# A hybrid decoder layer on one core: dense half tiles put between the attention's steps, VectorE's splits put behind the next row block, and the late conditioning rows cut into 64 slices

## The chip, the cores and the metric

The kernel runs on 1 core of one Trainium2 chip. The metric is the device time of one execution in microseconds. The profile holds one execution, in which TensorE (PE), VectorE (DVE), ScalarE (ACT), GpSimd (POOL) and the queue of SyncE (SP) work side by side and wait for each other through semaphores.

## The reference

One layer with two sub-layers, for 512 tokens of width 1024, in float32.

```python
mod = silu(c) @ w_ada + b_ada                      # six rows of 1024
sh1, sc1, g1, sh2, sc2, g2 = split(mod, 6)
h = rmsnorm(x, norm1_g) * (1 + sc1) + sh1
q, k, v, ga, gb, z, xbc, dt = split(h @ w_in)
ya = diff_attention(q, k, v, ...)                  # 8 heads, two softmaxes per head, causal
yb = ssd_mixer(z, xbc, dt, ...)                    # conv, silu, chunked scan, 4 groups of 8 heads, 4 chunks
merged = sigmoid(ga) * (ya @ w_branch_a) + sigmoid(gb) * (yb @ w_branch_b)
x = x + g1 * (merged @ w_out)
h2 = rmsnorm(x, norm2_g) * (1 + sc2) + sh2
x = x + g2 * moe_ffn(h2, ...)                      # 64 experts, top 8, plus a shared expert
```

The first two of the six rows (sh1, sc1) are needed before anything else. The other four (g1, sh2, sc2, g2), called the late rows here, are first needed at the output projection.

## The kernel before

`plan_steps` writes one list of steps, and every engine walks the same list in the same order: TensorE, ScalarE, VectorE and GpSimd each do their own share of a step and then go on to the next, so an engine that waits in a step holds up all its later ones. SyncE streams the weight units of 1 MB through a ring of four buffers.

A dense step is one output tile of 128 x 512. It is a sum over 8 blocks of 128 (4 for the two branch projections), and each block costs three matmuls, since each float32 operand is held as a high and a low part. So a tile of 8 blocks is 24 matmuls, one of a branch is 12. Dense tiles go to PSUM banks 0 and 1 in turn, and ScalarE takes them out. The two parts of a weight unit are made in a "split" step: ScalarE writes the high part (`split_hi`, L1104), VectorE the low part (`split_lo`, L1618). The splits of a set of tiles are placed behind the first tiles of the set before it.

The order of the steps before the experts is:

1. the early rows of `mod`, the normed input `hT`, and the small dt work
2. for each half of the heads (`hf` 0 and 1): 4 tiles each of q, k and v; the norm and rotation of q and k on VectorE (L1748 to L1765); their transposes (`qkT`); the attention itself; and 8 tiles of branch a
3. 8 tiles of the gate `ga`; 2 tiles of `bc` and 4 of `xs` for group 0 of the scan
4. for each of the 4 groups: the small products of the group ("bc"), 4 tiles of `z` with the group's convolutions on VectorE (L1837, L1839), the transposes of the convolved rows ("xs", L1507), then the four chunks with one dense tile of the next group's `bc` and `xs` ahead of each of the first chunks; then the norm and 8 tiles of branch b
5. the merge, the output projection, the second norm, the router, the shared expert, and the loop over 64 experts.

The attention of one half is one step of the list. Inside it each engine runs 21 turns, 4 heads with 4 row blocks each and 5 turns to drain. In turn n TensorE makes the scores of n (L1438, L1441), the transposes of the weights of n-2 (L1458) and the product with v of n-3 (L1466). Scores alternate between banks 4, 5 and banks 0, 1, so scores n wait for the exponentials of n-2. VectorE takes the row maximum (L1795) and multiplies it by -0.125 (L1796), then forms the weights of n-1 (L1779 to L1783); in every fourth turn it also norms the head's rows (`inverse_root`, L1807), for which TensorE then waits at L1451. ScalarE does the exponentials (L1207).

In a chunk of the scan, GpSimd builds `ua` (L1043), one buffer, as soon as the matmuls that read it for the chunk before (L1478, `segments`) are done. TensorE reads it in `segments(ch + 1)`, the last thing of the part of chunk ch.

The late rows take 16 units of 1 MB of `w_ada`. GpSimd loads them into two buffers (`load_mod`, L1029), and it issues the load of unit n+2 only when VectorE has used unit n:

```python
if n >= 2:
    pool.wait_ge(S["mod_used"], late_mods[n - 2]["mod"])
```

VectorE multiplies and adds their rows (`mod_rows`, L1630, L1632, four instructions for each unit), and TensorE adds over the partitions with a matrix of ones into bank 7 (L1347). All this lies between the tiles of branch a (`hf` 1), `ga`, `bc` and `xs`, and TensorE's first step of the scan waits until all eight 512-column pieces are in (`mod_ev` 12).

Of the kernel before, what the change touches and what calls it, by code (L numbers as in the profile page):

```python
# [12 lines left out]

# [75 lines left out]
CONV = (4, 5, 0, 1, 2, 3)  # L89


def plan_steps(w):
# [7 lines left out]
    steps, dense, early, late_mods = [], [], [], []  # L100
# [24 lines left out]
    later = []  # L125

    def mod_unit():
        j, h = next(late)
        u = unit(halves(w["w_ada"], j * 512)[h])
        u.update(late=len(late_mods), mod=9 + len(late_mods), tag=j, half=h)  # L130
        late_mods.append(u)
        item("modu", j, u=u)
        if h:
            later.append([2, "modp", j])
            later.append([3, "modt", j])

    def out_mod(b, o, mod=True):
        out(b, o)
        for x in list(later):
            x[0] -= 1  # L140
            if x[0] == 0:
                item(x[1], x[2])
                later.remove(x)
        if mod:
            mod_unit()
# [6 lines left out]
    late = iter([(j, h) for j in range(4, 12) for h in range(2)])  # L152
    for hf in range(2):
        whole(base("row", ("q", hf), halves(w["w_in"], OQ + hf * 512), 4))
        whole(base("row", ("k", hf), halves(w["w_in"], OK + hf * 512), 4))
        whole(base("row", ("v", hf), halves(w["w_in"], OV + hf * 512), 4))
        item("qkT", hf)
        item("attn", hf)
        if hf:
            item("late_in", 0)  # L160
        for b in range(2):
            x = base("branch", ("a", hf, b), [[(0, 512, 0, 4, cols(w["w_a"], hf * 512, 4, b * 512))]], 4)
            for o in range(4):
                out_mod(x, o, hf and o % 2)
    for b in range(2):
        x = base("col", ("ga", b), halves(w["w_in"], OGA + b * 512), 4)
        for o in range(4):
            out_mod(x, o)
    item("spill", 0)

    xs = lambda g: base("col", ("xs", g), halves(w["w_in"], OX + g * 512), 4)
    bc = lambda g: base("col", ("bc", g), [[(0, 128, 0, 8, cols(w["w_in"], 0, 8, OB + g * NS, NS)),
                                            (128, 256, 0, 8, cols(w["w_in"], 0, 8, OC + g * NS, NS))]], 2, 8)
    conv = lambda g, *qs: [item("conv", g, q=q) for q in qs]
    silu = lambda g, *qs: [item("silu", g, q=q) for q in qs]
    y, x = bc(0), xs(0)
    for o in range(2):
        out_mod(y, o)
    for o in range(4):
        out_mod(x, o, o < 2)  # L180
        if o >= 2:
            conv(0, 2 + o)
            silu(0, 2 + o)
    item("modt", 11)
    for g in range(G4):
# [14 lines left out]
        out(*fill["xs"][0])  # L200
        for p in (0, 1, 2, 3, "last", "norm"):
            part(p)
            for f in fill.get(p, ()):
                out(*f)
            if p in (3, "last"):
                out(x, 2, ui=(p == "last") * 1)
            if p in ("last", "norm"):
                out(x, 3, ui=(p == "norm") * 1)
        for b in range(2):
            x = base("branch", ("b", g, b), [[(0, 512, 0, 4, cols(w["w_b"], g * 512, 4, b * 512))]], 4)  # L210
            for o in range(4):
                out(x, o)
                if g < G4 - 1 and (b, o) in ((0, 1), (0, 3)):
# [34 lines left out]
    order = [dict(kind="split", u=u) for u in dense[0]["u"]]  # L248
    for s in steps:
        order.append(s)  # L250
        order.extend(dict(kind="split", u=u) for u in before.get(id(s), ()))
    for s in order:
        s.setdefault("tag", None)
    return order, units, late_mods, outs[0], {b["tag"]: b["out0"] for b in dense}


def build(nc, x, c, positions, w_ada, b_ada, norm1_g, w_in, q_norm_g, k_norm_g, lambda_qk, subln_g,
# [41 lines left out]
    stat = sb("stat", [P, 5, 32])  # L299
# [53 lines left out]
    q_rows = sb("q_rows", [P, 2, NT, HALF * P])  # L353
    sb.at = work
    ya_hl = sb("ya_hl", [P, HALF, 2, T], F32R)
    v_rows = sb("v_rows", [P, NT, HALF * P])
# [5 lines left out]
    xbc = sb("xbc", [P, 6, T + 3])  # L362
    cv = sb("cv", [P, 6, T])
    b_rows = sb("b_rows", [P, NT, NS])
    cbm = sb("cbm", [P, NT, P])
    ua = sb("ua", [P, GH, P])
    modraw_at = sb.at
# [5 lines left out]

    modraw = nc.alloc_sbuf_tensor_at("modraw", [P, 2, UNIT], F32, offset=modraw_at)
    sb.at = work
# [53 lines left out]
    with ExitStack() as ctx:  # L429
# [35 lines left out]
        def stages_out(s):  # L465
            name = s["tag"][0] if isinstance(s["tag"], tuple) else None
            return name in ("out", "sdn", "ga") or s["tag"] == ("gb", 1) or (
# [5 lines left out]
        x2_at = USED - 2 * NT - NT  # L473

# [516 lines left out]
        def _(pool):  # L991
# [25 lines left out]
            L(sel(out=causal[:], in_=causal[:], compare_op=ALU.is_ge, fill=NEG, base=0, pattern=[[-1, P]],  # L1017
# [6 lines left out]
            def load_mod(u):  # L1024
# [3 lines left out]
                dma = u["dmas"][0]  # L1028
                pool.dma_start(unit_view(modraw[:, n % 2], dma), dma[4]).then_inc(S[f"mod_in{n % 2}"], 16)  # L1029

            for s in steps:
# [32 lines left out]
                if kind_ == "spill":  # L1064
                    pool.wait_ge(S["stage_used"], 16)
# [29 lines left out]
        def _(act_e):  # L1095
# [41 lines left out]
            for s in steps:  # L1137
                kind, tag = s["kind"], s["tag"]
                if kind == "split":
# [18 lines left out]
                elif kind in ("row", "col", "branch"):  # L1158
# [7 lines left out]
                    if name in "qk":  # L1166
                        free(A(q_rows[:, "qk".index(name), o, :], src, ACT.Copy))
                    elif name == "v":
                        free(A(v_rows[:, o, :], src, ACT.Copy))
# [4 lines left out]
                    elif name in ("a", "b", "out", "sdn"):  # L1174
# [22 lines left out]
                elif kind == "attn":  # L1197
                    hf = tag
                    for n in range(4 * HALF + 5):
                        item = hf * 4 * HALF + n  # L1200
                        if n < 4 * HALF:
                            j, qb = n // NT, n % NT
                            w_ = (qb + 1) * P
                            a.wait_ge(S["nmax"], item + 1)
                            wait(a, S["w_ready"], item - 1)
                            for m in range(2):
                                A(probs[:, n % 2, m, 0:w_], psum[:, (4, 0)[n % 2] + m, 0:w_], ACT.Exp,  # L1207
                                  bias=sm[:, n % 8, m:m + 1], scale=0.125,
                                  accum_out=sm[:, n % 8, 2 + m:3 + m]).then_inc(S["p_exp"], 1)
                        if n >= 8 and n % NT == 0:  # L1210
                            j = (n - 8) // NT
                            h = hf * HALF + j
                            a.wait_ge(S["yT_ps"], h + 1)
                            A(ya_hl[:, j, 0, :], bank(2), ACT.Copy, scale=colp[:, 96:97]).then_inc(S["yT_hi"], 1)
                        if 2 <= n <= 4 * HALF + 1:
                            n_ = n - 2
                            qb = n_ % NT
                            a.wait_ge(S["wT_ps"], item - 1)

                            wait(a, S["o_ps"], item - 3)  # L1220
# [765 lines left out]
```

## Time and profile before

| what | value |
|---|---|
| median of 3 runs | 1936.28 us (1935.77 to 1940.3) |
| time of the profiled execution | 1932.19 us |
| span of its instructions | 1930.4 us |
| PE busy | 1606.1 us (83%) |
| DVE busy | 1322.3 us (68%) |
| ACT busy | 934.2 us (48%) |
| POOL busy | 306.1 us (16%) |
| mean granted TensorE clock | 0.915 |

The span is the time from the first to the last instruction, and the profiled execution's own time is 1.8 us more. "Busy" is the time in which an engine had an instruction of its own running. A row of a timeline gives the start, the duration and the instruction, with the idle time of the engine just before it and who ended it in brackets. The granted clock is the share of full speed that TensorE was given: 1.00 is 2.4 GHz and 0.50 is 1.2 GHz.

### The profile page before, as it was taken

The numbers are of one execution on the slowest core, as the hardware profiler recorded it, in microseconds if no ns is written. First come the engines' busy times: TensorE is split into PE (matmuls) and PEld (weight loads), VectorE is DVE, ScalarE is ACT, GpSimd is POOL, SyncE is SP. The second block draws the span as 40 slices with busy tenths as digits, with TensorE's granted clock in tenths as the row PEclk, the third lists the DMA queues.
The fourth block names the chain that finished last, engine by engine and source line by source line (L and its number), as shares of the span: only waits on it lengthen the run. The fifth ranks groups of instructions, "written<-read, shape, count | busy, mean of one in ns | idle before, by whom it ended". The sixth has DMA issues, their size and how long they took to land.

```text
span 1930.4 us, 22703 instructions
## 1 busy us (share of the span) xinstructions
PE 1606.1 (83%) x7242; PEld 1255.4 (65%) x7243; DVE 1322.3 (68%) x1714; ACT 934.2 (48%) x1136; POOL 306.1 (16%) x298
## 2 busy tenths in 40 slices
PE   6697698699999999998974728999999779999950
PEld 1485586477777777775863516787777558877740
DVE  2486557777674775766556657798888448888849
ACT  2325433532234343342322127788888448888830
POOL 1000000011020101101100271222222122222210
PEclk9798899899999999998986869999999889999985
DMA  8021022068212122120431049899999459999948
GB/s 287 28 87 44 1 87 88 1 234 313 88 63 88 66 66 88 46 86 3 164 116 66 1 149 353 315 378 376 354 370 385 175 194 371 368 364 357 345 171 355
DMA packets 103538, 361.43 MB, mean 187 GB/s; under 512 B 19116, under 2 KB 29552, under 8 KB 76432
## 3 DMA queue, kind: packets, MB, share of 16 engines
q1 hardware_dynamic: 71472, 278.41, 38.9%
q0 software_dynamic: 27040, 62.07, 8.8%
q10 hardware_dynamic: 4928, 19.78, 2.6%
q8 instruction: 44, 0.72, 0.1%
q14 instruction: 54, 0.44, 0.1%
HBM read 352.18 MB, written 43.66 MB: 205 GB/s over the span
## 4 chain that ended last, share of the span: by engine, by line
PE 60%; DMA 15%; DVE 14%; ACT 4%; issue 4%; POOL 2%; ACTq 0%; SPq 0%; POOLq 0%; DVEq 0%
PE psum L1311 16%; PE psum L1313 15%; PE psum L1312 15%; DMA rawm<-in_w_exp_up 8%; DMA modraw<-in_w_ada 2%; PE psum L720 2%; POOL slot_table L571 2%; DMA rawm<-in_w_exp_down 2%; DVE ring L879 2%; PE psum L1533 2%; DVE ofin L962 1%; PE psum L1478 1%; PE psum L1466 1%; DVE modacc L1632 1%; PE psum L1438 1%
## 5 line engine op out<-in xcount | busy, mean ns | idle before, releaser
L879 DVE TENSOR_TENSOR ring<-rawm,ring 128x2048 fp32r<-128x2048 f32 x192 | 436.0, 2286 | 39.8 <-ACT ring L807 39.6
L807 ACT ACTIVATE ring<-rawm 128x2048 fp32r<-128x2048 f32 x192 | 368.1, 1918 | 94.5 <-DMA rawm<-in_w_exp_up 41.0
L1311 PE MATMUL psum<-ring,xT 128*128 128x512 f32 x528 | 223.8, 424 | 27.2 <-DVE ring L879 22.4
L1618 DVE TENSOR_TENSOR hl<-raw,hl 128x2048 fp32r<-128x2048 f32 x59 | 135.4, 2296 | 119.1 <-ACT hl L1104 118.5
L1313 PE MATMUL psum<-ring,xT 128*128 128x512 f32 x528 | 211.1, 400 | 0.0
L1312 PE MATMUL psum<-ring,xT 128*128 128x512 f32 x528 | 210.9, 399 | 0.0
L1311 PE MATMUL psum<-hl,hT 128*128 128x512 f32 x416 | 165.4, 398 | 11.2 <-DVE hT L1919 11.2
L666 POOL DMA_INDIRECT y_rows<-yb,row_of x64 | 98.4, 1538 | 439.7 <-ACT yb L851 430.1
L1313 PE MATMUL psum<-hl,hT 128*128 128x512 f32 x416 | 162.9, 392 | 0.0
L1312 PE MATMUL psum<-hl,hT 128*128 128x512 f32 x416 | 162.9, 392 | 0.0
L1311 PE MATMUL psum<-hT,hl 128*128 128x512 f32 x320 | 136.9, 428 | 1.3 <-DVE hl L1618 1.3
L1311 PEld LDWEIGHTS psum<-ring,xT 128*128 128x128 f32 x528 | 102.0, 193 | 54.8 <-DVE ring L879 22.9
L1313 PE MATMUL psum<-hT,hl 128*128 128x512 f32 x320 | 126.4, 395 | 0.0
L1312 PE MATMUL psum<-hT,hl 128*128 128x512 f32 x320 | 126.4, 395 | 0.0
L1313 PEld LDWEIGHTS psum<-ring,xT 128*128 128x128 f32 x528 | 101.7, 193 | 23.6
L1312 PEld LDWEIGHTS psum<-ring,xT 128*128 128x128 f32 x528 | 102.3, 194 | 18.2
L887 DVE TENSOR_TENSOR xT<-psum,xT 128x1024 fp32r<-128x1024 f32 x66 | 80.5, 1220 | 48.9 <-ACT xT L810 47.7
L1104 ACT ACTIVATE hl<-raw 128x2048 fp32r<-128x2048 f32 x59 | 112.5, 1908 | 0.1
L1111 ACT ACTIVATE stage<-psum 128x512 f32<-128x512 f32 x60 | 35.9, 598 | 157.6 <-PE psum L1313 144.8
L1311 PE MATMUL psum<-ring,aT 128*128 128x512 f32 x264 | 105.0, 398 | 4.1 <-DVE aT L891 4.1
L1313 PE MATMUL psum<-ring,aT 128*128 128x512 f32 x264 | 105.2, 398 | 0.0
L720 PE MATMUL psum<-ident,xg 128*128 128x128 f32 x512 | 69.2, 279 | 43.0 <-DMA xg<-h_rows,tok_of 28.5
(374 smaller groups left out, 3078.7 us busy)
## 6 DMA issues: line engine op xcount, KB each, us to landing
rawm<-in_w_exp_gate SPq DMA_DIRECT2D x64, 1024.0 KB, 11.8
rawm<-in_w_exp_up SPq DMA_DIRECT2D x64, 1024.0 KB, 14.7
rawm<-in_w_exp_down SPq DMA_DIRECT2D x64, 1024.0 KB, 9.6
raw<-in_w_in SPq DMA_DIRECT2D x36, 1024.0 KB, 5.1
modraw<-in_w_ada POOLq DMA_DIRECT2D x16, 1024.0 KB, 7.0
ysum<-y_rows ACTq DMA_DIRECT2D x16, 1024.0 KB, 9.1
raw<-in_w_ada SPq DMA_DIRECT2D x8, 1024.0 KB, 9.7
raw<-in_w_branch_b SPq DMA_DIRECT2D x8, 1024.0 KB, 5.1
```

Of the source, the lines that this page charges most:

```text
L571: pool.indirect_dma_start(slot_table, bass.IndirectOffsetOnAxis(ap=addr8i[:, t, k:k + 1], axis=0), tokid[:, t, k:k + 1], None).then_inc(S[ ...
L666: pool.indirect_dma_start(y_rows, bass.IndirectOffsetOnAxis(ap=row_of[:, e * NT:e * NT + 1], axis=0), yb[:, e % 2, :], None, bounds_check= ...
L720: ins = tr(xt_dst(k), src[:, k * P:(k + 1) * P], ident[:])
L807: A(ring[:, slot, 1, :], rawm[slot][:], ACT.Copy).then_inc(S["m_hi2"], 1)
L879: TT(ring[:, slot, 0, :], rawm[slot][:], ring[:, slot, 1, :].bitcast(F32), ALU.subtract).then_inc(S["m_lo2"], 1)
L887: return TT(xT[:, par, :, 1, :], psum[:, 0:2].rearrange("p b (k t) -> p (b k) t", t=P), xT[:, par, :, 0, :].bitcast(F32), ALU.subtract)
L1104: A(hl[:, u["n"] % RING, 1, :], raw[u["n"] % RING][:], ACT.Copy).then_inc(S["hi_done"], 1)
L1311: M(dst, lhs(0), rhs(0), start=first, stop=False)
L1312: M(dst, lhs(0), rhs(1), start=False, stop=False)
L1313: return M(dst, lhs(1), rhs(0), start=False, stop=last)
L1533: ins = M(psum[:, (6, 3)[ch % 2], h * HP:(h + 1) * HP], lm[:, ch % 2, h, :], xdt[:, 0, h * HP:(h + 1) * HP], start=True, stop=True)
L1618: TT(hl[:, slot, 0, :], raw[slot][:], hl[:, slot, 1, :].bitcast(F32), ALU.subtract).then_inc(S["lo_done"], 1)
```

## The change

- **Attention.** The 21 turns become 21 items of the list, and dense half tiles (4 of the 8 blocks, or a whole branch tile) are put between them. The first attention gets q, k and v of the second half of the heads, 24 halves. The second gets 8 tiles of branch a of the first half, 8 halves of `xs` and 2 whole tiles of `bc` of group 0. Scores have banks 4 and 5 alone, so scores n wait for the exponentials of n-1. Within the attention the work on q and k is handed to VectorE one piece per turn (two from turn 16 on), and VectorE's half of a split comes behind its work of the next turn ("lows"). `q_rows` and `v_rows` have a copy for each half of the heads.
- **Small operations.** The factor -0.125 is put into the tables of q, the causal mask is turned to +1e30, and the row maximum becomes a row minimum, which saves L1796; the product with lambda is one instruction instead of two (L1780, L1781).
- **Late rows.** 64 slices of 128 x 512 (256 KB) take the place of 16 units: one after each tile of branch a (second half) and of `ga`; two after each `z` tile; one after each dense tile that stands ahead of a chunk; two more around the norm, and two in branch b. They fill 16 slices ahead of the scans and 16 in each of groups 0 to 2. `modp` is now an ordinary small tile: one matmul pair into bank 0 or 1, taken out by ScalarE into the staging buffers and added by VectorE. The wait for `mod_ev` 12 at the start of the scans is gone.

```diff
+    def mods(count):
+        for j, k in itertools.islice(late, count):
+            u = dict(late=len(late_mods), mod=9 + len(late_mods), tag=j, k=k,
+                     src=w["w_ada"][k * P:(k + 1) * P, j * 512:(j + 1) * 512])
+            late_mods.append(u)
+            item("modu", j, u=u)
...
+    def attention(hf, fills):
+        pending = []
+        for n in range(STEPS):
+            item("attn", hf, n=n)
+            now = 1 if n < 4 * HALF else 2
+            for s in pending[:now]:
+                steps.append(dict(s, lag=True))
+            pending = pending[now:]
+            for b, o, ui in fills.get(n, ()):
+                out(b, o, ui=ui)
+                steps[-1]["lag"] = True
+                if ui != 0:
+                    pending += norm_of(b, o)
+        steps.extend(pending)
...
+    parts = [(b, o, ui) for b in [qkv(n, 1) for n in "qkv"] for o in range(4) for ui in range(2)]
+    attention(0, {n: parts[n:n + 1] if n < STEPS - 3 else parts[2 * n - STEPS + 3:2 * n - STEPS + 5]
+                  for n in range(STEPS)})
...
+    fills = {n: [(a0[n // 4], n % 4, None)] for n in range(8)}
+    fills.update({8 + n: [(x, n // 2, n % 2)] for n in range(8)})
+    fills.update({17: [(y, 0, None)], 19: [(y, 1, None)]})
+    attention(1, fills)
...
         for o in range(4):
             out(z, o)
+            mods(2)
             conv(g, *((0,), (1, 2), (3,), ())[o])
...
         out(*fill["xs"][0])
+        mods(1)
         for p in (0, 1, 2, 3, "last", "norm"):
             part(p)
             for f in fill.get(p, ()):
                 out(*f)
+                mods(1)
...
+                if b == 0 and o < 2:
+                    mods(1)
...
+            if b == 0 and g < G4 - 1:
+                mod_rows(6 + 2 * g)
+                mod_rows(7 + 2 * g)
...
-                pool.dma_start(unit_view(modraw[:, n % 2], dma), dma[4]).then_inc(S[f"mod_in{n % 2}"], 16)
+                pool.dma_start(modraw[:, n % 2], u["src"]).then_inc(S[f"mod_in{n % 2}"], 16)
...
-                            wait(pe, S["p_exp"], 2 * (item - 1))
+                        wait(pe, S["p_exp"], 2 * item)
...
-                        if g == 0:
-                            pe.wait_ge(S["mod_ev"], 12)
```

The waits in `load_mod` are unchanged, with n now counting slices.

## Rows read from the trace of the kernel before

**Rows 1.** Busy time in stretches: start:end, us, PE, PEld, DVE, ACT, POOL, PEclk, DMA share, GB/s
```profile
161.40:226.50 65.10, 42.56 (x232) 30.19 (x233) 43.85 (x155) 35.57 (x131) 0.00 (x0) 0.80 0.00 1
226.50:250.80 24.30, 24.30 (x99) 19.88 (x98) 7.63 (x4) 10.29 (x11) 0.00 (x0) 0.90 0.14 45
250.80:316.20 65.40, 65.40 (x290) 53.97 (x289) 49.28 (x87) 16.20 (x17) 0.00 (x0) 1.00 0.26 86
321.90:387.00 65.10, 42.36 (x232) 30.18 (x233) 43.86 (x155) 35.74 (x132) 0.00 (x0) 0.80 0.00 1
387.00:505.10 118.10, 110.53 (x450) 86.17 (x449) 91.06 (x108) 35.59 (x37) 16.66 (x22) 0.96 0.73 253
613.30:721.50 108.20, 104.25 (x475) 81.74 (x475) 73.00 (x95) 41.36 (x54) 14.64 (x8) 0.98 0.22 69
829.60:946.20 116.60, 103.67 (x428) 79.97 (x427) 66.71 (x88) 42.78 (x53) 11.89 (x7) 0.90 0.17 54
```

**Rows 2.** TensorE's waits in the first attention: us in total, times, longest
```profile
PE psum L1451 <- DVE o_rows L1807: 17.6, 4, 5.4
```

**Rows 3.** VectorE's groups in the first attention: busy us, mean ns, idle before
```profile
L1795 DVE TENSOR_REDUCE sm<-psum 128x2 f32<-128x1024 f32 x4 | 4.9, 1225 | 1.5 <-PE psum L1441 1.4
L1783 DVE SCALAR_TENSOR_TENSOR wgt<-probs,sm 128x512 f32<-128x512 f32 x4 | 3.0, 752 | 0.1
L1807 DVE TENSOR_TENSOR o_rows<-o_rows,stat 128x512 f32<-128x512 f32 x4 | 2.8, 692 | 0.1
L1591 DVE TENSOR_TENSOR stat<-stat 128x4 f32<-128x4 f32 x12 | 1.9, 162 | 0.4
```

**Rows 4.** VectorE's low splits in the tiles of the second q, k and v
```profile
L1618 DVE TENSOR_TENSOR hl<-raw,hl 128x2048 fp32r<-128x2048 f32 x5 | 11.5, 2291 | 1.0 <-ACT hl L1104 0.9
```

**Rows 5.** ScalarE's exponentials of the widest row block, first attention
```profile
L1207 ACT ACTIVATION_READ_ACCUMULATOR probs<-psum,sm 128x1 f32 x32 | 6.3, 196 | 0.0
L1207 ACT ACTIVATE probs<-psum,sm 128x512 f32<-128x512 f32 x8 | 5.4, 682 | 3.7 <-ACT o_sq L1233 1.3 <-issue 1.3 <-DVE sm L1796 1.0
```

**Rows 6.** VectorE's timeline, four multiply-adds of one unit of the late rows
```profile
405.56 3.11 DVE L1632 SCALAR_TENSOR_TENSOR modacc<-modraw,silc,modacc 128x512 f32<-128x512 f32 x4
```

**Rows 7.** Group 1 of the scan, TensorE's timeline: two `segments`
```profile
651.35 1.94 PE L1478 MATMUL psum<-ua,later 128*128 128x512 f32 x4
...
662.07 1.94 PE L1478 MATMUL psum<-ua,later 128*128 128x512 f32 x4
```

**Rows 8.** The same group, ScalarE's timeline: eviction and high split after the filling tile
```profile
658.82 0.60 ACT L1183 ACTIVATE xbc<-psum 128x512 f32<-128x512 f32 x1 [4.46 <-PE psum L1313]
659.31 1.90 ACT L1104 ACTIVATE hl<-raw 128x2048 fp32r<-128x2048 f32 x1
```

**Rows 9.** The same, VectorE's timeline: the low split
```profile
661.25 2.29 DVE L1618 TENSOR_TENSOR hl<-raw,hl 128x2048 fp32r<-128x2048 f32 x1 [1.94 <-ACT hl L1104]
```

**Rows 10.** GpSimd's timeline: a load of the late rows, and `ua` of two chunks
```profile
408.96 0.75 POOL L1029 DMA_DIRECT2D modraw<-in_w_ada  x1 [3.85 <-DVE modacc L1632]
...
618.05 1.90 POOL L1043 TENSOR_TENSOR ua<-upper,aa 128x1024 f32<-128x1024 f32 x1 [45.38 <-PE psum L1478]
...
653.37 2.07 POOL L1043 TENSOR_TENSOR ua<-upper,aa 128x1024 f32<-128x1024 f32 x1 [6.14 <-PE psum L1478]
```

**Rows 11.** TensorE's timeline in the last group: an idle time of 4 us
```profile
876.51 2.06 PE L1528 MATMUL psum<-cv,b_rows 128*128 128x512 f32 x2 [4.07 <-DVE cv L1868]
```

**Rows 12.** Busy time in the stretches behind two idle times, last group (PEclk last but two)
```profile
876.50:887.00 10.50, 10.49 (x27) 6.99 (x28) 5.12 (x6) 1.55 (x2) 3.48 (x2) 0.51 0.01 2
...
900.00:907.00 7.00, 7.00 (x24) 5.80 (x25) 4.57 (x7) 1.45 (x4) 0.00 (x0) 0.53 0.00 0
```

**Rows 13.** Group 1, VectorE's timeline: the last of four convolutions
```profile
637.25 2.33 DVE L1839 SCALAR_TENSOR_TENSOR cv<-xbc,convw,cv 128x512 f32<-128x512 f32 x3
```

**Rows 14.** Group 1, TensorE's timeline: the transposes behind the convolutions
```profile
640.98 1.09 PE L1507 MATMUL psum<-ident,cv 128*128 128x128 f32 x8 [1.21 <-ACT cv L1196]
```

**Rows 15.** DMA issues: KB each, median us from issue to landing
```profile
wr<-in_w_router POOLq DMA_DIRECT2D x1, 256.0 KB, 2.9
```

More of the change, by code:

```diff
@@ L123, in whole, with mod_rows @@
         out(b, *range(b["nout"]))
[L125 to L145, printed above, removed]
+    def mods(count):
[4 more added lines that the diff above has]
+            item("modu", j, u=u)
+    def mod_rows(j):
+        b = dict(kind="modp", tag=("modp", j), u=[], nout=1, out0=outs[0], steps=[])
+        outs[0] += 1
+        rows_of.append(b)
+        out(b, 0)
     for j in range(4):
@@ L151, in plan_steps @@
     item("h", 0)
[L152 to L164, printed above, removed]
+    late = iter([(j, k) for j in range(4, 12) for k in range(KD)])
@@ new lines, in plan_steps @@
+    for n in "qkv":
+        b = qkv(n, 0)
+        for o in range(4):
+            out(b, o)
+            steps.extend(norm_of(b, o))
+    item("qkT", 0)
+    parts = [(b, o, ui) for b in [qkv(n, 1) for n in "qkv"] for o in range(4) for ui in range(2)]
+    attention(0, {n: parts[n:n + 1] if n < STEPS - 3 else parts[2 * n - STEPS + 3:2 * n - STEPS + 5]
+                  for n in range(STEPS)})
+    item("qkT", 1)
+    a0 = [branch_a(0, b) for b in range(2)]
+    x, y = xs(0), bc(0)
+    fills = {n: [(a0[n // 4], n % 4, None)] for n in range(8)}
@@ L165, in plan_steps @@
+    fills.update({8 + n: [(x, n // 2, n % 2)] for n in range(8)})
+    fills.update({17: [(y, 0, None)], 19: [(y, 1, None)]})
+    attention(1, fills)
+    item("late_in", 0)
+    for b in range(2):
+        x = branch_a(1, b)
+        for o in range(4):
+            out(x, o)
+            mods(1)
+    conv = lambda g, *qs: [item("conv", g, q=q) for q in qs]
+    silu = lambda g, *qs: [item("silu", g, q=q) for q in qs]
     for b in range(2):
@@ L167, in plan_steps @@
         for o in range(4):
-            out_mod(x, o)
-    item("spill", 0)
[L171 to L184, printed above, removed]
+            out(x, o)
+            mods(1)
+            if b == 1 and o < 2:
+                conv(0, 4 + o)
+            elif b == 1:
+                silu(0, 2 + o)
+        if b == 0:
+            mod_rows(4)
+    item("spill", 0)
+    mod_rows(5)
     for g in range(G4):
@@ L473, in build @@
         x2_at = USED - 2 * NT - NT
+        spill_at = sum(1 for s in itertools.takewhile(lambda s: s["kind"] != "spill", steps) if stages_out(s))
         def route(v, L):
@@ new lines, in _ @@
+                    n = s["n"]
+                    item = hf * 4 * HALF + n
+                    if n < 4 * HALF:
+                        j, qb = n // NT, n % NT
+                        w_ = (qb + 1) * P
+                        a.wait_ge(S["nmax"], item + 1)
+                        wait(a, S["w_ready"], item - 1)
+                        for m in range(2):
+                            A(probs[:, n % 2, m, 0:w_], psum[:, 4 + m, 0:w_], ACT.Exp,
+                              bias=sm[:, n % 8, m:m + 1], scale=-1.0,
+                              accum_out=sm[:, n % 8, 2 + m:3 + m]).then_inc(S["p_exp"], 1)
@@ new lines, in _ @@
+                    if 3 <= n <= 4 * HALF + 2:
+                        n_ = n - 3
+                        j, qb = n_ // NT, n_ % NT
+                        pe.wait_ge(S["wT_ev"], item - 2)
+                        wait(pe, S["o_ev"], item - 4)
+                        for b in range(qb + 1):
+                            ins = M(psum[:, (7, 3)[n_ % 2], 0:VD], wT[:, n_ % 2, b, :],
+                                    v_rows[hf][:, b, j * VD:(j + 1) * VD], start=(b == 0), stop=(b == qb))
+                        ins.then_inc(S["o_ps"], 1)
@@ L1695, in _ @@
                     continue
-                if kind == "split":
+                if kind == "lo":
                     split_lo(s["u"])
```

351 lines of the change are left out of this document (180 added, 171 removed).

## The prediction

> **What bounds the kernel now.** I read the stretches first [rows 1]. The change touches everything from the first attention (161.4 us) to the end of the scan's third group (829.6 us); the last group only keeps its old work, and the experts start later or sooner by whatever is won or lost ahead of them. In the tiles of q, k and v TensorE is busy all the time at full clock: 65.4 us for 12 tiles of 24 matmuls, so 5.45 us for a tile and 0.227 us for a matmul. In each attention it is busy for only 42.5 of 65.1 us and is granted 0.80 of its clock. 42.5 x 0.80 = 34 us is the attention's matmul work at full clock. Its largest wait is for VectorE's norm of a head's rows, 17.6 us in four pieces [rows 2]. The 118.1 us between the second attention and the scans hold 22 tiles worth 98 us, and 20 us of small matmuls and waits. A scan group takes 108.2 us with TensorE at 0.98 of its clock and hardly idle: here TensorE is the bound, and every wait put into it is paid in full.
>
> **First attention, with q, k and v between its turns.** Before, both cost 65.1 + 65.4 = 130.5 us. TensorE alone would now need 34 + 65.4 = 99.4 us: the lower bound. VectorE had 43.85 us of work in the attention and 49.3 us in the tiles [rows 1]. The change takes out 32 small instructions of about 0.16 us [rows 3], 5.2 us. 38.7 + 49.3 = 88 us, and some 240 instructions with gaps of about 0.03 us [rows 3] make 95. It can't be spread evenly. In turns 0 and 1 there is little for VectorE, so these run at TensorE's pace (2 x 4.3 us). In turns 2 to 18 it has about 92 us, 5.4 us for a turn where TensorE has 4.8. Behind them come a last norm of 3.4 us (13 small instructions and 0.69 us [rows 3]) and TensorE's transposes and last two halves, 6.0 us. That is 110 us. VectorE is at times early and waits for scores, since a turn without a split or a norm is shorter than TensorE's: I add 5 and take 115 us, with 99.4 and 122 as bounds. Gain 15 us (8 to 31).
>
> **Second attention, with branch a, `xs` and `bc`.** Before: 65.1 + 24.3 + 6 x 5.45 = 122 us. TensorE needs 34 + 96 x 0.227 + 32.7 = 88.5 us. VectorE has only 38.7 + 5 splits of 2.29 us [rows 4] = 50 us, so it bounds nothing on the whole, but one wait stays. Behind the scores of the widest block come the minimum (1.23 us), the weights (0.75 us and two small ones) and the norm of 3.4 us, about 5.9 us with the hand-overs [rows 3]. TensorE is at the transposes of that head after 3.9 us, half tile included, so it waits 2.0 us, three times. The new chain from scores to the next scores, 1.23 us and two exponentials of 0.88 us [rows 5] plus hand-overs, 3.3 us, just fits behind what TensorE has to do in the widest turn, and easily in the others. With 6 us of waits, and 3.5 us for the clock and for turns without filling, I take 98 us (90 to 104). Gain 24 us (18 to 32).
>
> **From the second attention to the scans.** 6 tiles have moved away. What stays is 96 x 0.227 + 8 x 5.45 = 65.4 us, two small tiles of 0.45 us, some 2.3 us for the last slice behind the last gate tile (eviction, product, and one multiply-add of 0.78 us [rows 6]), and 2 to 3 us at the start. 71 us against 118.1 - 32.7 = 85.4: gain 14 us (12 to 16). The multiply-adds, 64 x 0.78 = 50 us in all, were on VectorE before as well; 16 of 64 stay here and fit between the tiles.
>
> So the scans start 54 us earlier (38 to 79).
>
> **The slices in the scans.** This is what I think decides. GpSimd walks the same list. At each slice it issues the load of the slice after next, and for that it waits until VectorE has used this one. A slice now stands directly ahead of the parts of chunks 0, 1 and 2, and behind it in GpSimd's queue stands the `ua` of the next chunk, for which `segments` waits on TensorE. Before, nothing stood between: the `ua` for chunk 1 started at 618.05 us, right behind the product that freed the buffer, and was needed at 651.35 us [rows 7, 10]. VectorE in its turn gets to the slice only behind the low split of the filling tile, and this only behind ScalarE's eviction and high split. The chain, all from rows of group 1: ScalarE starts on the filled tile at 658.82 us and is done with the high split at 661.21 us [rows 8]; low split to 663.54 us [rows 9]; slice 0.78 us; GpSimd answers 0.29 us after VectorE is done [rows 6, 10]; the issue costs 0.75 us for a unit of four times as many packets, and I take 0.55; `ua` 1.90 to 2.07 us [rows 10]; about 0.1 us to TensorE. `ua` is there at about 667.2 us, and TensorE needs it at 662.07 us [rows 7]: a wait of 5.1 us. For chunk 1, where the part ahead is shorter, the same sum gives 5.9 us, for chunk 3 5.1 us: 16.1 us in a group, in groups 0, 1 and 2.
>
> Each such wait also costs clock. After 4.07 us of idling TensorE was granted 0.51 in the next 10.5 us, after another idle time 0.53 in 7 us [rows 11, 12]: 5.1 or 3.3 us of work lost. I take 3.4 us a wait (0 to 5.1), since in the attentions, with like pauses, the level came back after mostly 7 us. 10.2 us in a group. The Trainium skill ("TensorE: Matmul & The Clock Gate", section "Why this matters for your kernels") says to leave no idle gaps over about 3 us between bursts of matmuls, or the clock falls to half; the trace agrees at 4.07 us. By it every one of the nine waits would pay, and the change is what makes them.
>
> **The z tiles.** The two slices behind each tile stand ahead of the convolutions, on VectorE, which today runs them back to back and ends them at 639.58 us, TensorE's transposes starting at 640.98 us [rows 13, 14]. Six slices ahead of the last convolution are 4.6 us, of which the transposes see 3.9. TensorE then idles over 5 us: 3.4 more for the clock (0 to 5.1). 7.3 us in a group. The loads are two slices ahead, and 256 KB took 2.9 us [rows 15] where 3.6 us lie between; I count nothing, and 1 us a group for the high end.
>
> **Branch b.** Two small tiles for the late rows, 0.9 us of TensorE, and VectorE, nearly full there, gets two slices and two adds, 3 us; with two staging buffers TensorE waits for some of it. 2.5 us in a group (1 to 4).
>
> In a group 16.1 + 10.2 + 7.3 + 2.5 = 36 us, for three groups 108 us. Without any loss of clock it is 22.5 x 3 = 67; with 5.1 us for every wait it is 45 x 3 = 133. The last group has no slices.
>
> **Sum.** -54 + 108 = +54 us on the profiled execution's 1932.2 us: 1986 us. It stands 0.2% under the median of the runs shown, which I leave within the rounding. The reading can tell apart some 0.3%, 6 us.
>
> **Rivals.**
> - *`ua` does not hold TensorE up.* If the slice were used early (nothing of a split in its way), GpSimd would be free before TensorE arrives. Then only the z tiles and branch b cost, about 10 us a group, 30 in all, and the gain of the attentions stays: 1932 - 54 + 30 = 1908 us, faster. The 6.1 us that `ua` had between request and need [rows 7, 10] speak for it, the order of split and slice against it. It decides if the waits cost under 2 us each with their clock; 0.10.
> - *The attentions gain all that TensorE allows, and the waits in the scans cost no clock.* 1932 - 79 + 67 = 1920 us. Against it: VectorE has as much to do as TensorE in the first attention, and clock was lost after such pauses [rows 12]. Near it, with part of the clock lost, lies no change. 0.10, half of it no slower than now.
> - *VectorE bounds both attentions and the splits that lag behind hold up the tiles,* so that nearly nothing is gained there (15 us), with the full loss in the scans: 1932 - 15 + 108 = 2025 us. It needs the pieces of the norm to fall always on turns with a split. 0.08.
> - My forecast, 0.72, with its own range from 1950 to 2020 us.
>
> The range that leaves out 2 in 10 goes from 1925 to 2028 us. Slower 0.80, within 0.3% 0.05, faster 0.15.
>
> **What the profile after would show.** Nine waits of 5 to 6 us of TensorE for `ua` at the later `segments` of groups 0 to 2, none in group 3; `ua` starting behind a DMA issue and not behind `segments`; each followed by half clock. Groups 0 to 2 of about 144 us, the last of 116. The first attention at 115 us with VectorE over 80% busy, the second at 98 us, TensorE over 85% busy in both. The prediction is wrong if GpSimd gets to `ua` in time, or if the clock stays up behind pauses of 5 us; and in the other direction if scores wait for VectorE in most turns.

## The result, and the profile after

The changed kernel takes 1970.49 us (median of 4 runs, 1969.21 to 1973.65) against 1936.03 us for the kernel before in the same session: a ratio of 1.0191, 95% interval 1.0163 to 1.0219. It is 1.9% slower. The profiled execution took 1969.68 us with a span of 1967.9 us, 37.5 us more than the span before.

The stretches of the changed kernel, to be laid beside [rows 1]: the first attention with q, k and v; the second attention; the tiles up to the scans; the four scan groups. Columns as in [rows 1]:

```profile
160.90:273.00 112.10, 100.46 (x520) 75.82 (x521) 89.23 (x213) 51.12 (x149) 0.00 (x0) 0.97 0.13 41
...
278.40:374.50 96.10, 87.69 (x472) 65.46 (x472) 50.98 (x128) 52.66 (x152) 0.00 (x0) 0.98 0.16 46
374.50:446.60 72.10, 68.60 (x296) 54.57 (x295) 45.03 (x50) 29.78 (x31) 12.24 (x23) 1.00 0.54 179
446.60:587.90 141.30, 116.67 (x479) 88.72 (x478) 87.92 (x107) 42.89 (x56) 22.52 (x26) 0.88 0.30 98
587.90:728.70 140.80, 115.31 (x479) 87.49 (x478) 90.18 (x112) 42.87 (x56) 20.46 (x24) 0.89 0.26 82
728.70:867.30 138.60, 114.58 (x479) 86.98 (x478) 89.84 (x116) 42.80 (x56) 19.38 (x22) 0.90 0.24 80
867.30:983.60 116.30, 103.40 (x428) 79.73 (x427) 66.97 (x88) 42.78 (x53) 11.88 (x7) 0.90 0.16 55
```

The scans start at 446.6 us where they started at 505.1: 58.5 us won. Groups 0 to 2 take 420.7 us together, against 3 x 108.2 = 324.6: 96.1 us lost. The last group, without slices, takes 116.3 against 116.6. -58.5 + 96.1 - 0.3 = +37.3 us, which is the whole difference of the spans within 0.2 us; behind the scans nothing changed its length. Note that TensorE is busy for more time in a lost group (115.3 us against 104.3) while it does hardly more: of the extra 11 us 0.9 are the two small tiles, and nearly all the rest is the lower granted clock, 0.89 where it was 0.98.

TensorE's waits between 88 and 1000 us (total, times, longest):

```profile
PE psum L1526 <- POOL ua L1089: 45.1, 9, 5.4
PE psum L1553 <- ACT cv L1242: 18.0, 4, 5.0
PE psum L1499 <- DVE o_rows L1851: 15.7, 8, 2.5
PE psum L1561 <- DVE z_rows L1935: 10.3, 4, 2.8
PE psum L1357 <- ACT stage L1157: 6.7, 4, 3.0
...
PE psum L1486 <- ACT probs L1253: 3.0, 3, 1.7
PE psum L1394 <- DVE modacc L1670: 2.3, 1, 2.3
```

Nine waits for `ua` of about 5 us each head the list; the kernel before has none in the same range. The wait of the transposes for the convolutions (L1553) is 5.0 us in a group where it was 1.2 [rows 14]. The wait for a staging buffer (L1357 for `stage`), up to 3.0 us, is also new in group 1. The wait for `z_rows` is not: it takes 2.5 us in group 1 of both kernels. The norm's wait in the first attention is 8.5 of the 15.7 us, where it was 17.6 [rows 2].

One of the nine waits, in group 1 (start, us, engine, line), is [rows 7 to 10] once more with the slice in the way:

```profile
645.89 0.60 ACT L1229 ACTIVATE xbc<-psum 128x512 f32<-128x512 f32 x1 [4.93 <-PE psum L1359]
...
646.38 1.90 ACT L1150 ACTIVATE hl<-raw 128x2048 fp32r<-128x2048 f32 x1
...
648.32 2.29 DVE L1658 TENSOR_TENSOR hl<-raw,hl 128x2048 fp32r<-128x2048 f32 x1 [6.10 <-ACT hl L1150]
650.52 0.75 DVE L1670 SCALAR_TENSOR_TENSOR modacc<-modraw,silc,modacc 128x512 f32<-128x512 f32 x1
...
651.57 0.58 POOL L1075 DMA_DIRECT2D modraw<-in_w_ada  x1 [14.51 <-DVE modacc L1670]
...
652.16 1.91 POOL L1089 TENSOR_TENSOR ua<-upper,aa 128x1024 f32<-128x1024 f32 x1
...
654.12 3.78 PE L1526 MATMUL psum<-ua,later 128*128 128x512 f32 x4 [4.83 <-POOL ua L1089]
```

Read it downwards: eviction, high split, low split, slice, and only then GpSimd, which had stood at its load for 14.51 us, issues it and does `ua`. From the eviction's start to TensorE's 8.23 us pass; the prediction had 8.4 (from 658.82 to 667.2 us). And the four matmuls take 3.78 us where they took 1.94 [rows 7]: half the clock, right behind the wait.

The granted clock in three stretches that begin behind a `ua` wait (PEclk last but two):

```profile
654.10:667.10 13.00, 12.74 (x48) 8.62 (x48) 7.33 (x8) 3.42 (x3) 0.96 (x1) 0.85 0.00 1
636.10:646.00 9.90, 9.88 (x29) 6.62 (x30) 3.44 (x3) 1.14 (x2) 0.96 (x1) 0.76 0.00 1
671.70:680.00 8.30, 8.30 (x26) 5.55 (x27) 5.71 (x7) 1.63 (x3) 0.93 (x1) 0.80 0.01 3
```

13.0 x 0.15 = 1.95 us, 9.9 x 0.24 = 2.4 us and 8.3 x 0.20 = 1.7 us of work are lost, where the prediction took 3.4 us. Why it is less shows when the granted clock is read in steps of 0.2 us. The table has these three waits of group 1 and, below them, the two places from which the prediction took its price [rows 11, 12]; "lost" is half of the time that TensorE worked at 0.50:

| kernel | pause of TensorE | granted 0.50 | of that behind the pause | lost |
|---|---|---|---|---|
| changed | 630.75 to 636.12 | 634.0 to 641.0 | 4.9 us | 2.4 us |
| changed | 649.29 to 654.12 | 651.1 to 658.0 | 3.9 us | 1.9 us |
| changed | 666.87 to 671.69 | 668.1 to 675.0 | 3.3 us | 1.7 us |
| before | 872.44 to 876.51 | 876.6 to 886.8 | 10.2 us | 5.1 us |
| before | 896.78 to 899.85 | 900.5 to 907.4 | 6.9 us | 3.5 us |

In the changed kernel the clock falls while TensorE still waits, so a part of the time at half clock costs nothing; in the two places of the kernel before it falls when the pause is over. Behind all nine `ua` waits together TensorE works for 35.0 us at half clock: 17.5 us lost, 1.9 us a wait. So every one of them does cost clock. The Trainium skill ("TensorE: Matmul & The Clock Gate", "Why this matters for your kernels") says to leave no idle gaps over about 3 us between bursts of matmuls, or the clock goes back to half; the trace agrees for these nine. But a pause of 2.52 us, for `z_rows`, had a granted clock of 0.50 behind it as well (695.4 to 699.0 us), and one of 2.98 us, for the staging buffer, had not (1.00 from 714.4 to 719.0 us), so the length of a pause alone does not tell here.

### The profile page after: what moved, and what is told of

Read it like the earlier page. It is cut to its first block, busy times and chain, and to the rows that moved or that the text cites. A ratio compares the mean times of both kernels' runs of the same rounds, so it can differ in the third digit from the quotient of the medians.

```text
span 1967.9 us, 22771 instructions
## 1 busy us (share of the span) xinstructions
PE 1613.8 (82%) x7242; PEld 1249.5 (63%) x7243; DVE 1323.6 (67%) x1655; ACT 940.5 (48%) x1146; POOL 320.0 (16%) x346
## 4 chain that ended last, share of the span: by engine, by line
PE 53%; DVE 17%; DMA 14%; issue 6%; ACT 6%; POOL 3%; ACTq 1%; SPq 0%; POOLq 0%; DVEq 0%
PE psum L1357 14%; PE psum L1358 14%; PE psum L1359 14%; DMA rawm<-in_w_exp_up 6%; DMA rawm<-in_w_exp_down 4%; PE psum L1526 2%; DVE ring L926 2%; DVE cv L1884 2%; ACT hl L1150 2%; POOL slot_table L618 2%; PE psum L767 2%; DVE ofin L1009 1%; ACT ring L854 1%; DVE modacc L1670 1%; DVE hl L1658 1%
## 5 line engine op out<-in xcount | busy, mean ns | idle before, releaser
L1357 PE MATMUL psum<-ring,xT 128*128 128x512 f32 x528 | 223.9, 424 | 26.5 <-DVE ring L926 21.6
L1357 PE MATMUL psum<-hl,hT 128*128 128x512 f32 x416 | 167.9, 404 | 11.2 <-DVE hT L1964 11.2
L1357 PE MATMUL psum<-hT,hl 128*128 128x512 f32 x320 | 140.4, 439 | 0.8 <-DVE hl L1658 0.8
L1357 PEld LDWEIGHTS psum<-ring,xT 128*128 128x128 f32 x528 | 102.3, 194 | 54.5 <-DVE ring L926 21.5
L1358 PE MATMUL psum<-hT,hl 128*128 128x512 f32 x320 | 127.9, 400 | 0.0
L1359 PE MATMUL psum<-hT,hl 128*128 128x512 f32 x320 | 126.7, 396 | 0.0
L1358 PEld LDWEIGHTS psum<-ring,xT 128*128 128x128 f32 x528 | 102.7, 194 | 18.1
L1157 ACT ACTIVATE stage<-psum 128x512 f32<-128x512 f32 x68 | 40.4, 597 | 147.8 <-PE psum L1359 123.1
L1357 PE MATMUL psum<-ring,aT 128*128 128x512 f32 x264 | 104.9, 397 | 4.3 <-DVE aT L938 4.2
```

What stands on the lines that cost most here:

```text
L1157: A(stage[:, n % 2], src, func).then_inc(S["proj_free"], 1)
L1357: M(dst, lhs(0), rhs(0), start=first, stop=False)
L1358: M(dst, lhs(0), rhs(1), start=False, stop=False)
L1359: return M(dst, lhs(1), rhs(0), start=False, stop=last)
```

## The experiments

The edits are to the changed kernel. Ratios are to the kernel before, run beside it; the changed kernel stands at 1.0191, so that 0.001 is 1.93 us.

**e1_ua_first: GpSimd's loads out of the way of `ua`.** The load that belongs to a slice ahead of chunks 0 to 2 is kept back and issued behind that part's `ua` and skip product. Slices, splits and tiles stay where they are.

```
+                    while owed:
+                        load_mod(owed.pop(0))
...
                 if kind_ == "modu" and s["u"]["late"] + 2 < len(late_mods):
-                    load_mod(late_mods[s["u"]["late"] + 2])
+                    if last_part in ("xs", 0, 1):
+                        owed.append(late_mods[s["u"]["late"] + 2])
+                    else:
+                        load_mod(late_mods[s["u"]["late"] + 2])
```

> GpSimd issues the loads of the slices that stand ahead of chunks 0 to 2 only behind the chunk's ua and skip product; all else as in the changed kernel (1970.5 us). If GpSimd's place in line is the cause, the nine waits of 45.1 us for ua go, and with them about 25 us of half clock behind them: 1900 us (1890 to 1915), groups 0 to 2 of about 117 us. If the slices' own time on VectorE is what the chunks can't bear, the next wait (for the masked weights) takes the place of ua: 1945 us or more. If the clock costs little behind such waits: 1925 us.

Measured: 1905.11 us, ratio 0.988 (0.9858 to 0.9902), 3.1% under the changed kernel, and 1.2% under the kernel before. The stretch of group 1:

```profile
564.80:684.80 120.00, 108.75 (x478) 84.31 (x477) 85.18 (x113) 43.01 (x56) 23.50 (x24) 0.96 0.30 97
```

and TensorE's waits in it:

```profile
PE psum L1560 <- ACT cv L1249: 5.0, 1, 5.0
PE psum L1364 <- ACT stage L1164: 3.0, 1, 3.0
PE psum L1568 <- DVE z_rows L1942: 2.5, 1, 2.5
PE psum L1542 <- DVE stage L1907: 0.7, 1, 0.7
```

All nine waits for `ua` are gone, and the clock is back at 0.96. The three groups take 120.0, 120.0 and 120.1 us, 20.2 less in the mean. 15.0 us of that are the waits of a group, and 5.9 are the clock: TensorE's busy time in the three groups falls from 346.6 to 328.8 us, 2.0 us for each wait. A new wait of 0.7 us in each group, for `stage`, takes the rest back. The time named for the case that the clock costs little, 1925 us, did not come. The place of one DMA issue in GpSimd's queue is worth 60 us.

**e7_slice_before_tile: the slice ahead of its filling tile.** The same chain cut at another link: VectorE then does the slice before the low split of that tile, so that GpSimd's wait ends sooner. It also moves the slices to the other side of the tiles for TensorE's staging.

```
             for f in fill.get(p, ()):
-                out(*f)
                 mods(1)
+                out(*f)
```

(and the same two lines ahead of "xs").

> The slices ahead of chunks 0 to 2 stand before the filling tile instead of behind it; GpSimd's order and the number of slices are as in the changed kernel. If the wait for ua comes from the chain eviction, high split, low split, slice, load, ua, the nine waits shrink from 5.0 us to about 1 us or nothing, since VectorE has idle time ahead of the split, and the time falls by 45 us or more. If GpSimd itself is slow (issue plus 2 us of ua), the waits stay above 3 us.

Measured: 1920.8 us, ratio 0.9953 (0.9935 to 0.9971). The waits in group 1:

```profile
PE psum L1553 <- ACT cv L1242: 5.0, 1, 5.0
PE psum L1526 <- POOL ua L1089: 3.2, 1, 3.2
PE psum L1357 <- ACT stage L1157: 3.0, 1, 3.0
PE psum L1561 <- DVE z_rows L1935: 2.7, 1, 2.7
```

Two of the three waits are gone, and one of 3.2 us is left in each of the three groups, where "about 1 us or nothing" was expected; group 1 takes 125.5 us. At that wait (group 1) VectorE gets to the slice only at 633.92 us, behind its work on the chunk's outputs, and GpSimd's `ua`, from 635.55 us, takes 3.49 us beside VectorE's low split of 635.00 us, where it takes 1.91 us otherwise. With e1 this shows both ends of the chain: it needs the split ahead of the slice, and the load ahead of `ua`.

**e2_z_slices and e3_both: the slices between the z tiles.** Four slices go ahead of the z tiles and four behind the last, none ahead of the convolutions; e3 has e1's edit as well.

```
+        mods(4)
         for o in range(4):
             out(z, o)
-            mods(2)
+            if o == 3:
+                mods(4)
```

> Of the eight slices between a group's z tiles four go ahead of the first z tile and four behind the last, so none stands ahead of a convolution. If they delay the convolutions, TensorE's wait for ScalarE's silu goes from 5.0 us back to about 1.2 us in groups 0 to 2, and 2 to 3.4 us of clock each: 1952 us (1945 to 1960). If the four slices behind the last tile delay the chunk's inputs by as much, no change: 1970 us.

> Both edits together. If the two waits are independent the gains add up: 1882 us (1870 to 1895). If the removal of the ua waits leaves VectorE without the slack that hides the slices, the gain is smaller than the sum by 10 us or more.

Measured: e2 1947.22 us, ratio 1.0108 (1.0086 to 1.013); e3 1902.07 us, ratio 0.9856 (0.9826 to 0.9886). The waits of e2 in group 1:

```profile
PE psum L1528 <- POOL ua L1091: 14.1, 3, 4.8
...
PE psum L1555 <- ACT cv L1244: 1.2, 1, 1.2
PE psum L1576 <- DVE cv L1915: 0.4, 1, 0.4
```

The wait for the convolutions is back at its old 1.2 us, and the group takes 134.0 us instead of 140.8. 3.8 us of these 6.8 are that wait and 0.9 the shorter waits for `ua`; 0.4 is a new wait, so some 2.5 are left for the clock. But in e3 the gain over e1 is 0.5 us in group 1 (119.5 against 120.0), and the intervals of e1 and e3 overlap. The reason stands in e3's waits in group 1:

```profile
PE psum L1366 <- ACT stage L1166: 3.0, 1, 3.0
...
PE psum L1583 <- DVE cv L1922: 2.0, 1, 2.0
```

Four slices in a row behind the last z tile, 3.1 us of VectorE, hold up the chunk inputs behind them, and TensorE waits 2.0 us for these. In e2 that wait is 0.4 us. The slices moved the wait; they didn't take it all away. That both gains add up (1882 us) was a miss; the other case named beforehand, a gain smaller than the sum by 10 us or more, is what came (1902 us).

**e8_all and e12_all_sl: branch b relieved too.** e8 is e3 with the late rows' two small tiles behind the second half of branch b; e12 is e8 with the slices of e7 ahead of their tiles.

```
-            if b == 0 and g < G4 - 1:
+            if b == 1 and g < G4 - 1:
                 mod_rows(6 + 2 * g)
```

> The loads behind ua, the z slices moved as before, and the two small tiles of the late rows behind branch b's last tile instead of in its middle. If TensorE's 3 us wait for the staging in branch b and the time round it come from the small tiles among the adds, 3 to 4 us less in a group than with the first two edits: ratio 0.9856 down to 0.980. If VectorE's sum of work sets the time there, no change.

> The run with all three edits, with the chunk's slices ahead of the filling tile as well. The wait of 0.7 us for the chunk's outputs goes, and perhaps 1 us of a group: ratio 0.982 where it was 0.984; within the measurement of it otherwise.

Measured: e8 1896.57 us, ratio 0.9838 (0.9804 to 0.9872); e12 1893.88 us, ratio 0.9807 (0.9788 to 0.9827). Group 1 of e8:

```profile
561.90:675.50 113.60, 107.02 (x480) 82.54 (x479) 87.57 (x112) 42.06 (x55) 23.54 (x24) 0.98 0.32 103
```

The staging wait is gone, the clock is at 0.98 as before the change, and the three groups take 344.7 us, 114.9 in the mean: 4.6 less than e3's group 1. Only 2.1 us a group of that are the staging waits (6.3 us in e3's three groups). The rest is clock, and more than half of it lies behind waits that e8 has too, for the chunk inputs and for `z_rows`; that it comes from the edit is not shown. The medians differ by far less than the stretches, 0.9838 against 0.9856 with overlapping intervals: e3's profiled execution was the slowest of its four (1909.2 us), e8's the fastest (1891.17 us). So e8 over e3 is shown for the wait, and not for the time. e12 loses the wait of 0.7 us for `stage`, and its interval overlaps with e8's as well. 6.7 us a group over the 108.2 of the kernel before stay in e8.

**e9_spread, e10_spread_sl and e11_spread_early: no four slices in a row.** All three have e1's edit, the small tiles of e8, four slices ahead of the z tiles and two behind the last. The two slices that are then over go into branch b: e9 and e10 spread them to the end of it, e11 puts them early; e10 and e11 have the slices of e7 too.

```
# e9, e10
-                if b == 0 and o < 2:
+                if (b, o) in ((0, 0), (1, 1), (1, 2), (1, 3)):
                     mods(1)
# e11
-                if b == 0 and o < 2:
+                if o < 2:
                     mods(1)
```

> As the run with all three edits, but the slices of a group spread over VectorE's idle places: four ahead of the z tiles, two behind the last, four around the chunks as before, two around the norm, one behind the first and three behind the later tiles of branch b. The wait of 2.0 us for the chunk's inputs behind the z tiles should shrink to 0.4 us and take 1 to 2 us of clock with it: a group from 114.9 to 112 us, ratio 0.980. If VectorE's sum of work sets the group's time, nothing moves: 0.984.

> The same and the slices of the chunks ahead of the filling tile, where VectorE has idle time before the low split. If the slices behind the split push the chunk's inputs (a wait of 0.7 us in each group), 1 us less in a group than without: ratio 0.978. If that wait has another cause, equal to it within the measurement.

> The spread slices again, but branch b's four stand behind the first two tiles of each half, so that the last of them is used well before TensorE's small tiles behind the branch. If the late last slice was what cost the spread version its gain (19.7 us of TensorE's waits for modacc), these waits fall to about 2.3 us and a group takes 113 us: ratio 0.979. If the spreading itself is bad for branch b, the time goes into waits for the staging there and the ratio stays at 0.984 or above.

Measured: e9 1905.4 us, ratio 0.9876 (0.9858 to 0.9893); e10 1899.18 us, 0.9846 (0.9825 to 0.9867); e11 1889.39 us, 0.9779 (0.9759 to 0.98). The line of the waits that makes the difference, of e9:

```profile
PE psum L1403 <- DVE modacc L1679: 19.7, 4, 5.9
```

and of e11:

```profile
PE psum L1403 <- DVE modacc L1679: 6.5, 3, 3.1
```

and its group 1:

```profile
559.90:671.00 111.10, 105.97 (x480) 82.48 (x479) 87.23 (x114) 42.33 (x56) 22.02 (x25) 0.98 0.33 108
```

In e9 a slice stands right ahead of the small tiles that read its sum, and TensorE waits up to 5.9 us for it: eviction, two splits and the slice once more. Two tiles earlier, that is 1.1 us in group 1. So e9 and e10 missed what was expected of them (0.980 and 0.978): the wait for the chunk inputs is gone in both, and this one took its place. e11 came in as expected (0.979), with 6.5 us of waits for `modacc` where 2.3 were said. It has the lowest ratio: 2.2% faster than the kernel before, 4.0% faster than the changed one (0.9779 / 1.0191 = 0.960), with groups of 111.5, 111.1 and 114.1 us. Its interval still touches that of e12.

**e4_qkv_behind and e5_fill1_out: the attentions without their filling.** e4 puts q, k and v whole behind the first attention; e5 takes branch a, `xs` and `bc` out of the second. The rest of the change stays, its banks for the scores too.

```
# e4
-    attention(0, {n: parts[n:n + 1] if n < STEPS - 3 else parts[2 * n - STEPS + 3:2 * n - STEPS + 5]
-                  for n in range(STEPS)})
+    attention(0, {})
+    for b, o, ui in parts:
+        if ui:
+            out(b, o)
+            steps.extend(norm_of(b, o))
# e5
-    attention(1, fills)
+    for n in range(8):
+        out(a0[n // 4], n % 4)
+    attention(1, {})
+    whole(x)
+    whole(y)
```

> The changed kernel with the first attention left empty and q, k and v of the second half as whole tiles behind it. The interleaving is worth 130.5 us before against 112 us after in the stretches: 1989 us (1984 to 1993). If other parts of the change (fewer small instructions, banks 4 and 5 alone) make the empty attention faster or slower than the 65.1 us of before, this shows here: single-buffered scores would make it about 5 us slower, 1994 us.

> The changed kernel with the second attention left empty: the 8 tiles of branch a ahead of it, the 6 tiles of xs and bc behind it. By the stretches (65.1 + 21.8 + 32.7 us before, 96 us after) the filling is worth 23.5 us: 24 us over the changed kernel run (ratio to before about 1.031). If the single set of score banks slows the empty attention as it did in the first (some 18 us of waits for the exponentials in both), 28 us, ratio 1.033.

Measured: e4 1997.28 us, ratio 1.0352 (1.032 to 1.0384), 1.6% or 31 us over the changed kernel; e5 1996.93 us, ratio 1.0342 (1.0312 to 1.0372), 1.5% or 29 us over it. Both are nearer to the case named for a single set of banks (1994 us, and 28 us over) than to the sum of the stretches (1989 us, and 24 us over). In e4 it is more than the 18 us that the first stretch had won: the empty first attention now takes 74.2 us, where it took 65.1 [rows 1]. Its stretch in e4:

```profile
161.00:235.20 74.20, 43.97 (x227) 30.38 (x227) 39.25 (x122) 35.61 (x131) 0.00 (x0) 0.73 0.00 1
```

and TensorE's waits in it:

```profile
PE psum L1489 <- ACT probs L1256: 18.1, 12, 2.5
PE psum L1502 <- DVE o_rows L1854: 12.8, 4, 5.1
```

The 18.1 us for `probs` are scores that wait until the exponentials have emptied the only set of banks. With the filling they shrink to 3.0. So the change has a cost of 9 us inside the attention, and its filling hides it. That the cost is the second set of banks is read from these waits; no run keeps that set. Both parts have to go together, which the sum of the prediction (115 against 130.5) held as a whole and not by its parts.

**e6_lows_at_once: the lag of VectorE's low splits alone.** Each low split follows its high split again; tiles and slices as in the change.

```
-            (lows if s.get("lag") else order).append(dict(kind="lo", u=u))
+            order.append(dict(kind="lo", u=u))
```

> VectorE's low splits stand right behind ScalarE's high ones again and so ahead of the next turn's row minimum; 10 splits of 2.29 us in the two attentions. If the minima are what TensorE waits for, 5 to 12 us slower than the changed kernel; if TensorE's own work covers them, within 2 us of it.

Measured: 1991.08 us, ratio 1.0311 (1.0274 to 1.0347), 1.2% or 23 us over the changed kernel, and more than I expected. The first attention:

```profile
160.90:285.00 124.10, 104.57 (x528) 78.13 (x527) 89.27 (x213) 52.48 (x151) 0.00 (x0) 0.94 0.12 37
```

and TensorE's wait for `probs` in both attentions:

```profile
PE psum L1486 <- ACT probs L1253: 18.8, 9, 3.1
```

The stretch is 12.0 us longer, with VectorE just as busy (89.27 against 89.23 us). What counts is what a split of 2.29 us stands ahead of: there it is the minimum over the scores, on which the exponentials and the next scores hang.

## Why the prediction held, term by term

The direction, the mechanism and its place were right. The sum was 16.5 us too high, and one term of it makes most of that. The measured values of a group are means of groups 0 to 2.

| | predicted us | measured us |
|---|---|---|
| first attention with q, k, v | 115 | 112.1 |
| second attention | 98 | 96.1 |
| up to the scans | 71 | 72.1 |
| scans start earlier by | 54 | 58.5 |
| a group: waits for `ua` | 16.1 | 15.0 |
| a group: clock behind them | 10.2 | 5.8 |
| a group: z tiles, wait and clock | 7.3 | 6.6 |
| a group: branch b | 2.5 | 3.0 |
| a group: not taken apart | 0 | 1.6 |
| a group, all | 36 | 32.0 |
| the whole | +54 | +37.5 |

- **`ua`.** Right. The waits are 5.4, 4.8 and 4.8 us (5.9, 5.1 and 5.1 said), GpSimd starts `ua` behind a DMA issue, and the last group has none. e1 and e7 show that the queue is the cause, from both sides.
- **The clock behind a wait** is the term that was mis-sized: "I take 3.4 us a wait (0 to 5.1)". The clock read in small steps gives 1.9 us for a wait for `ua`, e1 gives 2.0, and the wait for the convolutions has 2.8. In the two places that I priced it from [rows 11, 12] the half clock began at the end of the pause and was paid in full; behind the `ua` waits it began inside the pause, 2.1 to 3.6 us ahead of its end in group 1. The terms of the clock were too high by 4.4 us a group behind `ua` and 0.6 behind the convolutions, 15 us in three groups. That, 3 us of shorter waits for `ua` and 4.5 us more gain ahead of the scans, less 1.5 us for branch b and the 5 us that are not taken apart, is 16 us, against the 16.5 by which the sum was off.
- **The z tiles.** The wait rose by 3.8 us (3.9 said); the clock behind it cost 2.8 us in the mean and not 3.4 (e2 gives some 2.5 for all the clock it moves). I had counted nothing for the loads. VectorE does wait for one, 1.68 us, but behind the last convolution, where it costs TensorE nothing that the waits show.
- **Branch b** was about right, though the waits were not priced one by one: the staging wait is 3.0 us at most and 2.1 in the mean of the three groups, and the small tiles add 0.9. In the changed kernel the clock stays up behind the two large staging waits (2.11 and 2.98 us long as pauses).
- **The attentions.** The first came out near the time that I worked out for VectorE. But the trace does not show VectorE as the bound alone: between 169.5 and 262 us it and TensorE are each busy for 83.5 of 92.5 us. The second came out near its sum too; its waits for the norm are 7.2 us in four, where I had 6 in three.
- **Slips of the working.** The 6.1 us that `ua` is said to have "between request and need" are GpSimd's idle time ahead of it; it was done at 655.44 us and read at 662.07, so it had 6.6 us. And the high end, "45 x 3 = 133", does not come out of its terms: 22.5 and four times 5.1 are 42.9 us, 129 for three groups. Neither moves the forecast.
- **The rivals.** *`ua` does not hold TensorE up* is refuted by the nine waits. Where e1 makes its condition hold, its time is nearly right: 1905 us, 1908 said. That is in part luck, since e1's three groups still lose 36 us where it had 30. *All that TensorE allows, and no clock* is refuted in both halves, by the 58.5 us (79 said) and by 3.78 us for 1.94; in the size of the clock, 1.9 us a wait, the truth lay about half way between it and my forecast. *VectorE bounds both attentions* is refuted by 112.1 and 96.1 us; e6 shows that it is the order of the splits that keeps it so.
- **What stays open.** Of the 6.7 us a group that e8 keeps over the kernel before, 0.9 are the small tiles, 2.0 the wait for the chunk inputs and 0.7 the one for `stage`; the other 3 are not taken apart. e5's profiled execution has the scans 37 us later than the changed kernel, where its median says 29; it was the slowest of its four, 2004.73 us, 7.8 above the median. What made it slower is not shown.

## What to carry to other kernels

A queue that runs in order makes each waiting item a barrier for all behind it: price a moved step by what stands behind it on every engine that it touches, a DMA issue that waits for its buffer above all, and put such an issue behind the work that others wait for. Then look at what the step itself waits for; here the slice was cheap (0.78 us), and what stood ahead of it on VectorE, together with what stood behind its load on GpSimd, cost 60 us. Spreading small work evenly is no aim by itself: e9 and e11 have the same number of slices in branch b, and what sets them apart is the place of the last one.

## What the runs showed of the hardware

A pause of about 5 us sent TensorE to half its clock each time (3.78 us for four matmuls of 1.94), but in group 1 it cost only 1.7 to 2.4 us of work, while a pause of 4.07 us in the last group had cost 5.1 [rows 11, 12]. The cost of a pause doesn't follow from its length alone. In these traces it follows from how much of the time at 0.50 lies inside the pause, as the table above shows. So a price taken from one pause does not carry over to another of about the same length.

VectorE's product of `xs_rows` and `dtp` takes 0.63 us, as in this line of VectorE's timeline in group 1:

```profile
622.95 0.63 DVE L1912 TENSOR_TENSOR cv<-xs_rows,dtp 128x512 f32<-128x512 f32 x1
```

and 2.87 us where GpSimd computes `ua` at the same time, 30 us later:

```profile
652.75 2.87 DVE L1912 TENSOR_TENSOR cv<-xs_rows,dtp 128x512 f32<-128x512 f32 x1
655.66 0.69 DVE L1913 TENSOR_TENSOR cv<-xs_rows,dtdec 128x512 f32<-128x512 f32 x1
```

GpSimd's `ua` runs from 652.16 to 654.07 us and its skip product to 655.06; the next product of the same shape, behind them, takes 0.69 us. This is no single case: in the changed kernel's four groups that product takes 2.82 to 2.87 us the nine times that `ua` and the skip product run beside it, and 0.63 to 0.69 us the seven other times; in the kernel before it takes 1.63 or 1.64 us the three times that `ua` alone does. In all twelve it ends 0.54 to 0.57 us after GpSimd's last instruction, as if it had waited for it. The Trainium skill ("GPSIMD Engine Reference", "Specifications") lists the SBUF interfaces as shared with VectorE, with contention where VectorE's instruction has two inputs in SBUF; the trace agrees, and puts the price at 2.2 us here. It had not entered the prediction, and in the changed kernel half of it lay beside a wait of TensorE's.
